# GpSimd instead of the sync engine issues the loads of cached keys and values

**Trace summary.** One profiled execution on the slowest core, in us unless ns is written; L12 is line 12 of the kernel. 1 busy time (PEld: TensorE's weight loads), 2 busy tenths in 40 slices (PEclk: granted clock), 3 DMA queues, 4 the chain that ended last, 5 costly groups with the idle time before them and its releaser, 6 DMA issues. The chain is left out here.

```text
span 1572.0 us, 40209 instructions
## 1 busy us (share of the span) xinstructions
PE 1510.4 (96%) x16265; PEld 1321.7 (84%) x16265; DVE 965.3 (61%) x2114; ACT 849.1 (54%) x1637; POOL 502.1 (32%) x652
## 2 busy tenths in 40 slices
PE   7999999999999999999999999899999889999997
PEld 6998889999998999989898898886777667787775
DVE  4437766433377878877787775337666656565652
ACT  5437777322266766678887874546777711111110
POOL 1102222200065656556565543305566100000000
PEclk9999999999999999999999999997999999999999
DMA  6310012124412212131211211659990478767641
GB/s 244 106 55 31 32 47 64 63 88 140 136 40 75 56 51 73 50 83 33 70 32 47 64 42 53 162 126 208 278 227 22 152 228 267 241 218 222 192 148 41
DMA packets 202230, 177.06 MB, mean 113 GB/s; under 512 B 91299, under 2 KB 186622, under 8 KB 199742
## 3 DMA queue, kind: packets, MB, share of 16 engines
q1 hardware_dynamic: 202046, 174.49, 38.9%
HBM read 124.75 MB, written 52.94 MB: 113 GB/s over the span
## 5 line engine op out<-in xcount | busy, mean ns | idle before, releaser
L49 PE MATMUL f_bank<-c_ht,c_whi 128*128 128x384 f32 (+1 forms) x864 | 310.3, 359 | 0.6
L51 PE MATMUL f_bank<-c_ht,c_wlo 128*128 128x384 f32 (+1 forms) x864 | 301.5, 349 | 0.9 <-issue 0.9
L50 PE MATMUL f_bank<-c_ht,c_whi 128*128 128x384 f32 (+1 forms) x864 | 301.1, 348 | 0.0
L633 POOL TENSOR_TENSOR f_scr<-f_scr 128x192 f32<-128x192 f32 (+1 forms) x180 | 113.7, 631 | 206.7 <-PE f_tps L1294 204.4
L49 PEld LDWEIGHTS f_bank<-c_ht,c_whi 128*128 128x128 f32 x864 | 162.1, 188 | 14.8 <-DVE c_wlo L929 3.0
L50 PEld LDWEIGHTS f_bank<-c_ht,c_whi 128*128 128x128 f32 x864 | 162.3, 188 | 10.2 <-issue 1.3
L51 PEld LDWEIGHTS f_bank<-c_ht,c_wlo 128*128 128x128 f32 x864 | 162.2, 188 | 10.1 <-issue 1.3
L49 PE MATMUL a_s<-a_whi,a_mhi 128*128 128x512 f32 (+1 forms) x306 | 124.7, 407 | 0.0
L50 PE MATMUL a_s<-a_wlo,a_mhi 128*128 128x512 f32 (+1 forms) x306 | 121.3, 396 | 0.0
L878 ACT ACTIVATE f_scr<-f_scr 128x384 f32<-128x384 f32 (+1 forms) x180 | 92.2, 537 | 38.9 <-POOL f_scr L634 38.5
L1088 DVE COPY_PREDICATED f_scr<-f_scr,f_tps 128x384 f32<-128x384 int32 (+1 forms) x150 | 94.5, 630 | 21.6 <-PE f_tps L1294 5.9
(11 more groups left out here) (406 smaller groups left out, 3740.5 us busy)
## 6 DMA issues: line engine op xcount, KB each, us to landing
f_wraw<-in_w_in SPq DMA_DIRECT2D x27, 512.0 KB, 4.1
zs<-f_stage SPq DMA_DIRECT2D x48, 192.0 KB, 2.5
a_k<-in_ck SPq DMA_DIRECT2D x48, 192.0 KB, 4.6
a_v<-in_cv SPq DMA_DIRECT2D x48, 192.0 KB
f_scr<-in_xp SPq DMA_DIRECT2D x16, 512.0 KB, 4.1
a_x<-in_xp SPq DMA_DIRECT2D x16, 512.0 KB, 5.8
out_y_prompt<-a_y SPq DMA_DIRECT2D x16, 512.0 KB, 2.9
zt<-f_stage SPq DMA_DIRECT2D x38, 192.0 KB, 1.8
```

What stands on the lines that cost most here:

```text
L49: nc.tensor.matmul(out, w_hi, m_hi, start=start, stop=False)
L50: nc.tensor.matmul(out, w_hi, m_lo, start=False, stop=False)
L51: return nc.tensor.matmul(out, w_lo, m_hi, start=False, stop=stop)
L633: G.tensor_tensor(d[:, :, hs:], b[:, :, hs:], r, ALU.subtract)
```

**Old kernel.**

| | us |
|---|---|
| median of three runs | 1574.92 |
| profiled execution, its own time | 1573.69 |
| its span | 1572.0 |
| TensorE (PE) busy | 1510.4 (96%) |
| VectorE (DVE) busy | 965.3 (61%) |
| ScalarE (ACT) busy | 849.1 (54%) |
| GpSimd (POOL) busy | 502.1 (32%) |

**Reference program.**

```python
SEQ = 2048; DEC_BATCH = 8; DEC_SEQ = 8; D_MODEL = 1024; HEAD_DIM = 64; A_HEADS = 6
DILATED = ((128, 1), (512, 4), (2048, 16))
...
    else:                                   # samples: cached keys and values, then the 8 new ones
        k_buf, v_buf = kv_buf
        n_buf = k_buf.shape[1]
        k_all = jnp.concatenate([k_buf.astype(ka.dtype), ka], axis=1)
        v_all = jnp.concatenate([v_buf.astype(va.dtype), va], axis=1)
        branches = [dilated_branch_sample(qa, k_all, v_all, w, r, n_buf) for (w, r) in DILATED]
    o_a = combine_by_denominator(branches).reshape(bsz, s, A_WIDTH) * jax.nn.silu(ga.astype(jnp.float32))
...
    mixed = jnp.concatenate([o_a, o_b, o_c], axis=-1).astype(x.dtype)
    y = x + mixed @ w_out
...
y_prompt = rmsnorm(xp, final_norm_g)
y_sample = rmsnorm(xs, final_norm_g)
```

**Patch.** The functions that load cached keys and values, `load_k` and `load_cached`, move from the program of the sync engine to that of GpSimd, with the waits in front of them. The destinations, the sizes and the semaphores are the same. On GpSimd the first key load stands behind the set-up work `sg` and no longer behind `load_mixed(2)`. All other transfers stay with the sync engine.

```diff
--- before.py
+++ after.py
@@ -1960,20 +1960,6 @@
                         dst = gs[c % 2][lane * HD:(lane + 1) * HD, hp * 2 * CLS:(hp + 1) * 2 * CLS].rearrange("p (s t) -> p s t", t=CLS)
                         sp.dma_start(dst, blocks[:, i0:i1 + 1:i1 - i0, :]).then_inc(g_in[c % 2], 16)
 
-            def far_of(cache, b, j):
-                return cache[b, j * MM * r3:(j + 1) * MM * r3, :].rearrange("(m r) c -> m r c", r=r3)[:, 0:NT, :]
-
-            def load_k(b):
-                for j in range(FJ):
-                    sp.dma_start(kk[b % 2][:, j, :], far_of(io["ck"], b, j)).then_inc(ck_in[b % 2], 16)
-                sp.dma_start(kk[b % 2][:, FJ:KT, :], io["ck"][b, FAR:WIN, :].rearrange("(p n) c -> p n c", n=NJ)).then_inc(ck_in[b % 2], 16)
-
-            def load_cached(b):
-                for j in range(FJ):
-                    sp.dma_start(vv[:, j, :], far_of(io["cv"], b, j)).then_inc(Z["v_in"], 16)
-                sp.dma_start(vv[:, FJ:KT, :], io["cv"][b, FAR:WIN, :].rearrange("(p n) c -> p n c", n=NJ)).then_inc(Z["v_in"], 16)
-                sp.dma_start(vv[:NT, KT, :], zt[SEQ + b * NT:SEQ + (b + 1) * NT, TV:TV + AW]).then_inc(Z["v_in"], 16)
-
             def load_query(b):
                 rows = zs[b * NT:(b + 1) * NT, 0:AW].partition_broadcast(MM)
                 sp.dma_start(qrep[:], rows).then_inc(Z["q_rep"], 16)
@@ -2071,13 +2057,10 @@
                     load_x(1)
                     sp.wait_ge(Z["lo"], BASE + 1)
                     load_mixed(2)
-                    used_of(sp, 3)
-                    load_k(0)
                 elif kind == "pp" and n == 0:
                     used_of(sp, NH - 1)
                     for dst, z in ((qs, ZQ), (ks, ZK), (ga, ZGA)):
                         sp.dma_start(dst[:], zf[z * P:(z + 3) * P, SEQ:T].rearrange("(c p) t -> p c t", p=P)).then_inc(Z["par_in"], 16)
-                    load_cached(0)
                     for b in range(2):
                         stored(sp, 2 * NH - 2 + b)
                     sp.dma_start(gfin[:], io["final_norm_g"].partition_broadcast(P)).then_inc(Z["g_in"], 16)
@@ -2086,17 +2069,10 @@
                     sp.dma_start(zs[0:NS, 0:AW], qtok[:]).then_inc(Z["q_out"], 16)
                     sp.wait_ge(Z["q_out"], BASE + 16)
                     load_query(0)
-                    sp.wait_ge(Z["w_lo"], BASE + KM)
-                    load_k(1)
                 elif kind == "sk" and n + 1 < NB:
                     sp.wait_ge(Z["k_turned"], BASE + 3 * n + 3)
                     sp.wait_ge(Z["summed"], BASE + n + 1)
                     load_query(n + 1)
-                    if n + 2 < NB:
-                        load_k(n + 2)
-                elif kind == "so" and n + 1 < NB:
-                    sp.wait_ge(Z["o_sum"], BASE + n + 1)
-                    load_cached(n + 1)
                 elif kind == "pt" and 1 <= n <= NTILE - 2:
                     sp.wait_ge(Z["lo"], BASE + n + 1)
                     load_mixed(n + 2)
@@ -2114,6 +2090,20 @@
         @block.gpsimd
         def _(pool):
             G = nc.gpsimd
+            def far_of(cache, b, j):
+                return cache[b, j * MM * r3:(j + 1) * MM * r3, :].rearrange("(m r) c -> m r c", r=r3)[:, 0:NT, :]
+
+            def load_k(b):
+                for j in range(FJ):
+                    pool.dma_start(kk[b % 2][:, j, :], far_of(io["ck"], b, j)).then_inc(ck_in[b % 2], 16)
+                pool.dma_start(kk[b % 2][:, FJ:KT, :], io["ck"][b, FAR:WIN, :].rearrange("(p n) c -> p n c", n=NJ)).then_inc(ck_in[b % 2], 16)
+
+            def load_cached(b):
+                for j in range(FJ):
+                    pool.dma_start(vv[:, j, :], far_of(io["cv"], b, j)).then_inc(Z["v_in"], 16)
+                pool.dma_start(vv[:, FJ:KT, :], io["cv"][b, FAR:WIN, :].rearrange("(p n) c -> p n c", n=NJ)).then_inc(Z["v_in"], 16)
+                pool.dma_start(vv[:NT, KT, :], zt[SEQ + b * NT:SEQ + (b + 1) * NT, TV:TV + AW]).then_inc(Z["v_in"], 16)
+
             G.iota(pcol[:, 0:1], pattern=[[0, 1]], base=0, channel_multiplier=1).then_inc(S["iota"], 1)
             G.iota(near_d, pattern=[[-P, 2], [-1, NC], [-NC, QR]], base=P, channel_multiplier=0).then_inc(S["iota"], 1)
             G.iota(far_d, pattern=[[-1, CLS]], base=CLS - P, channel_multiplier=1).then_inc(S["iota"], 1)
@@ -2187,6 +2177,20 @@
                         _, ms, w = p.shape
                         by_row = wt[h % 2][:, far, :].rearrange("p (m i) -> p m i", i=SB)[:, m0:m0 + ms, i]
                         G.tensor_tensor(p, p, by_row.unsqueeze(2).to_broadcast([P, ms, w]), ALU.mult).then_inc(S["scaled"], 1)
+                elif kind == "pp" and n == 0:
+                    used_of(pool, 3)
+                    load_k(0)
+                    load_cached(0)
+                elif kind == "sq":
+                    pool.wait_ge(Z["w_lo"], BASE + KM)
+                    load_k(1)
+                elif kind == "sk" and n + 2 < NB:
+                    pool.wait_ge(Z["k_turned"], BASE + 3 * n + 3)
+                    pool.wait_ge(Z["summed"], BASE + n + 1)
+                    load_k(n + 2)
+                elif kind == "so" and n + 1 < NB:
+                    pool.wait_ge(Z["o_sum"], BASE + n + 1)
+                    load_cached(n + 1)
                 elif kind == "sg":
                     turned_of(pool, NH - 1)
                     used_of(pool, NH - 1)
```

**After the run.** The kernel now needs 1.3% more time.

The changed kernel took 1594.69 us (median of four runs, 1588.61 to 1597.66) against 1573.62 us for the kernel before, run beside it: a ratio of 1.013, with an interval of 1.0109 to 1.0152. It is 21 us slower. Run again later, it took 1591.13 us (1588.17 to 1593.43) against 1572.92 us, a ratio of 1.0108 (1.0076 to 1.0141). The median of its eight runs is 1592.6 us. The profiled execution took 1595.63 us, with a span of 1593.9 us.

What follows compares the result with a forecast made beforehand. In the projection stage TensorE was taken to set the time, through what it waits for. A loss of 20 us less a gain of 7 us made about +13 us, which gave 1588 us, with a range of 1574 to 1606 us.

Steps and rivals of the forecast that it cites:

- That TensorE's waits set the time in this stage: Projection stage: TensorE sets the time, so what counts is what it waits for; the change removes one wait.
- That the wait for the gates would go: Start of the projection stage: nearly all of TensorE's 7.29 us wait goes; gain 8 to 10 us, less about 2.
- That the eight value loads in front of the root delay TensorE in steps 9, 15 and 25: Steps 9, 15 and 25: value loads make `pg` 5 to 7 us late, costing 15 to 20 us in all.
- The clock: Behind the three stalls of steps 9, 15 and 25: a lower clock costs 3 to 5 us more.
- The sum: Whole kernel: +20 us less 7 us, about +13 us, which gives 1588 us.
- The strongest way to the other side: Steps 9, 15, 25: six issues take 3.98 us, `pg` 2 us late; 6 us cost, 9 gained, 1572 us.
- The cost of 22 issues in front of GpSimd's first root: Start: GpSimd has 22 issues to get through before its first `pg`, about 2 us off the gain.
- The 7.3 us that should have gone: Start of the projection stage: TensorE's 7.29 us wait for the last of the samples' loads, nearly all to go.

**Why the prediction was right in its time and wrong in two of its steps.**

The kernel became 21 us slower for two reasons. GpSimd issued 5.9 MB of loads beside a small transfer that TensorE waits for (the samples' gates), and later it had eight value loads in front of the reciprocal root (`pg`) on which the next tile and a sample's far scores (`far_rows`) hang. Each reason is about half of the loss: with the root taken before the value loads, the changed kernel took 1580.9 us instead of 1592.6 us; with the first loads held back until the gates had landed, 1582.8 us; with both, 1572.4 us, the same as the kernel before beside it (1572.9 us). The two parts, 11.7 and 9.8 us, add up to 21.5 us, and both together gave back 20.2 us.

The loss divides at the first sample's matmuls on `far_rows`. These rows run from there to the end of the span, in this order: the kernel before, the changed kernel in two profiles, only the loads held back, only the root first, both. Each gives the stretch, its length, the busy time of PE, PEld, DVE, ACT and POOL, the granted clock, the DMA share and GB/s:

```profile
1308.02:1572.00 263.98, 248.53 (x1716) 194.98 (x1716) 139.56 (x247) 40.52 (x89) 8.10 (x15) 0.97 0.59 184
1317.41:1593.90 276.49, 254.91 (x1716) 198.27 (x1716) 139.54 (x247) 40.52 (x89) 61.09 (x113) 0.94 0.53 173
1312.76:1586.40 273.64, 252.07 (x1716) 196.86 (x1716) 139.55 (x247) 40.52 (x89) 61.09 (x113) 0.95 0.55 175
1301.99:1581.10 279.11, 257.40 (x1716) 200.30 (x1716) 139.58 (x247) 40.53 (x89) 61.17 (x113) 0.93 0.53 172
1312.29:1576.30 264.01, 248.51 (x1716) 194.83 (x1716) 139.57 (x247) 40.51 (x89) 61.66 (x113) 0.97 0.57 181
1302.78:1566.80 264.02, 248.53 (x1716) 194.86 (x1716) 139.54 (x247) 40.59 (x89) 61.76 (x113) 0.97 0.57 182
```

Wherever the root is in time the rest takes 264.0 us, whoever issues the loads. Where it is late, it takes 9.7 to 15.5 us more (two further runs with the late root took 275.2 and 279.5 us). What is left of the loss lies before that point: the changed kernel gets to this point 9.4 us later than the kernel before in one profile and 4.7 us later in the other.

- **That TensorE's waits set the time in this stage** was right. Between the first profiles, 21.9 us apart, the two waits grew by 11.7 and 5.3 us and TensorE's busy time by 5.5 us; 0.6 us less of other idle time makes up the rest. In the second profile of the changed kernel, 14.4 us above the kernel before, the waits grew by 4.1 and 5.9 us and the busy time by 6.5 us.
- **That the wait for the gates would go** (a gain of 8 to 10 us, less 2 us) was the step that failed most, in its sign. The prediction counted the sync engine's time: with the key loads off its queue the three small loads were issued 6 us sooner, and that came true (1268.0 us instead of 1273.9 us). It took for granted that they would meet less traffic. They met more. In the kernel before, the gates stood behind the first 2.0 MB of keys on the sync engine's queue, but ahead of 2.0 MB of values and the next 2.0 MB of keys. On GpSimd's queue nothing held those back: 22 loads, 5.9 MB, were issued between 1265 and 1277 us, and the gates landed after 25.7 us instead of 8.9 us. TensorE waited 19.0 us (11.4 us in a second profile) instead of 7.3 us. With no cached loads in flight they took 4.7 us, with only the first keys 10.7 us, one profile each. Loads issued by ScalarE instead of GpSimd held the gates up for 18.2 us, so it is no trait of GpSimd's queue alone. This agrees with the Trainium skill, "DMA: Bandwidth & Descriptors", section "Issuing engines are not separate DMA queues", by which transfers from any issuing engine end up on the same 16 DMA engines and interleave.
- **That the eight value loads in front of the root delay TensorE in steps 9, 15 and 25** was right in its mechanism and its places. Its size was wrong. GpSimd issued a 192 KB load in 0.56 us, not in 1.0 to 1.2 us, and the root began 4.2 us after the first of the eight issues in step 9. VectorE waited 2.17 us for it instead of 0.65 us, so it was 1.5 us late and not 5 to 7 us; in step 25 it was 3.1 us late (a wait of 3.75 us). TensorE's waits for `far_rows` grew from 1.6 or 1.7 us to 3.20, 3.13 and 4.79 us, by 1.5, 1.5 and 3.1 us. That third one is longer because GpSimd stood 1.54 us before its last issue there, for a reason that no row names. With the root first they were back (7.2 us in all, against 8.0 us before).
- **The clock** was forecast to cost 3 to 5 us behind the three stalls, and cost 3.5 to 8.9 us. The rows above show it: the same 1716 matmuls kept TensorE busy 248.5 us where the root was in time (granted clock 0.97) and 252.1 to 257.4 us where it was late (0.95 to 0.93). The other 6.1 or 6.2 us of each difference are the three longer waits. After the 4.79 us of the changed kernel the granted clock was at its lower level (1.2 GHz, 0.50) for 5 us and partly there for 5 more; each row of this view is a stretch, its length, the busy time of PE, PEld, DVE, ACT and POOL, the granted clock, the DMA share and GB/s:

```profile
1526.00:1531.00 5.00, 0.77 (x10) 0.44 (x7) 5.00 (x6) 0.74 (x2) 0.00 (x0) 0.77 0.89 327
1531.00:1536.00 5.00, 4.36 (x20) 2.66 (x21) 1.16 (x4) 0.00 (x0) 0.00 (x0) 0.50 0.06 20
1536.00:1541.00 5.00, 5.00 (x17) 3.95 (x17) 2.93 (x8) 0.90 (x2) 0.00 (x0) 0.71 0.00 0
```

  At the same place the kernel before, with 1.69 us of wait, kept the full clock:

```profile
1512.00:1517.00 5.00, 3.97 (x27) 2.81 (x28) 3.00 (x7) 0.00 (x0) 0.00 (x0) 1.00 0.59 217
1517.00:1522.00 5.00, 5.00 (x28) 4.17 (x27) 1.49 (x5) 0.90 (x2) 0.00 (x0) 1.00 0.01 3
```

  Short waits do lower it at other places of the kernel before (0.66 after 1.69 us in step 10), so this is a matter of more often and for longer. The cost varies between profiles with the same waits (6.4 and 3.5 us in the two of the changed kernel), and what decides it stays open. It also explains why holding the loads back gave only 9.8 us: TensorE came to the first `far_rows` 10.8 to 15.4 us sooner than in the changed kernel, and the low clock behind the late roots took 2.6 to 5.5 us of that back.
- **The sum**, 20 us less 7 us, fell inside its range by luck: two errors partly cancel. What was forecast as a gain of 7 us was a loss: with only that part of the change left (the root taken first), the kernel was 6.7 us slower than the kernel before (1580.9 against 1574.2 us). What was forecast as 20 us was about 12 us.
- **The strongest way to the other side**, issues by GpSimd as short as the sync engine's short ones, did come true (3.20 us for six, against the 3.98 us that it named; the root was 1.5 us late, against its 2 us), and the time it gave, 1572 us, was wrong, because it rested on the same gain at the start.
- **The cost of 22 issues in front of GpSimd's first root**, put at 2 us, was not seen in the changed kernel: its issues ended at 1277.3 us, and it took that root at 1296.5. It appeared once the loads were held back. With both faults mended VectorE stood 5.99 us for that root, and TensorE waited 2.1 us for the tile behind it.
- **The 7.3 us that should have gone** were not won even without the traffic. With both faults mended TensorE did not wait for the gates, but it waited 4.13 us for the first sample's `far_rows` instead of 1.75 us, behind that late root and behind a transfer of the queries that took 8.9 us beside the held loads instead of 3.9 us. In the profile 5.2 us of the gain were left (1302.8 against 1308.0 us at that point); over all runs it is not clear of the noise (1572.4 against 1572.9 us, with an interval from 4 us faster to 3 us slower).

**What to carry to other kernels.**

One queue is also an order: moving loads to another engine's queue takes away the turn in which they stood behind small, urgent transfers. Ask what holds the moved loads back now; if the answer is nothing, let them wait for the urgent transfer's semaphore, and look at what they meet next, since here they then stood in front of another root. On an engine that issues loads and also computes one small operand of a chain, put the operand first: here the operand came 4.2 to 5.9 us after the first of eight issues, and the reorder alone gave 11.7 us of 1592.6 us. Where a stall can lower the clock, price both: the three waits grew by 6.1 us, and the late root cost 9.7 to 15.5 us.

**What the runs showed of the hardware.**

- A load of 192 KB cost GpSimd 0.56 us and one of 768 KB 0.64 us in the median, with the DMA engines nearly full (3.25 to 3.56 us for six at the start of the stage) as with them less busy (3.20 us). Before the last of its 120 issues it stood 1.54 us with the late root and 0.96 us with the root first, and not at all when the first 22 issues were ScalarE's; why stays open. The sync engine took between 0.56 and 1.93 us to issue the same 96 KB of gates, and 3.75 to 6.40 us for six loads of 192 KB; the spread follows no count of cached loads in flight (1.85 and 0.61 us in the two profiles of the changed kernel).
- The same loads make larger packets on GpSimd's queue: 5.91 MB in 1616 packets, against 3040 packets from ScalarE's.
- One and the same kernel had the gates landing after 25.7 us in one profile and 18.4 us in the next; so one landing beside full DMA engines says little by itself. TensorE reached the first sample's `far_rows` 4.7 us apart in these two.
